# Gate products of the seven-product FFN units: three of four quarters made by Pool instead of VectorE

## The chip, the core and the metric

The kernel runs on one core of a Trainium2 chip. The core has five engines that run their own instruction streams and meet at semaphores: TensorE (PE, with its weight loads shown apart as PEld), VectorE (DVE), ScalarE (ACT), GpSimd (POOL, called Pool here) and SyncE (SP), which here only issues transfers. The metric is the device time of one execution in microseconds.

## The reference

The program is a decoder trunk of two residual layers over 256 tokens of width 1024, in float32. Each layer has a mixer (layer 0: pooling and differential attention; layer 1: convolution and block attention) and then a SwiGLU FFN of inner width 2816:

```python
hn = rms_norm(h, norm_ffn_g[layer])
h = h + (jax.nn.silu(hn @ ffn_w_gate[layer]) * (hn @ ffn_w_up[layer])) @ ffn_w_down[layer]
```

The product that the change touches is the `*` in this line: silu of the gate half times the up half.

## The kernel before

Every matrix product is made of three: each float32 weight slab (128 x 2048) is split into a rounded high part (ScalarE, line 684 or 972, into `w_hi`) and a remainder (VectorE, line 1135, `next_lo`, into `w_lo`), so each slab costs one 2048-column pass on ScalarE and one on VectorE. TensorE takes the slabs in a fixed order that is written out by hand, as are the orders on all other engines.

The FFN's inner width is cut into 11 chunks of 256. Chunks 2 to 9 are taken in pairs, at a = 2, 4, 6, 8 in both layers. Such a pair is a *unit*: its gate and up products, for two halves of the tokens, are made with seven block products instead of eight (a scheme like Strassen's). A unit's result comes in four quarters of 128 x 512, of which the left 256 columns are gate values and the right 256 are up values. Quarters 0, 2 and 3 are finished by a VectorE addition (`seven_add`, line 1677) and lie in SBUF, in `work` or `early`; quarter 1 stays in PSUM (`bank`). For each quarter j:

- ScalarE takes the silu of the left half (`seven_silu`, line 1024) into one of two temporaries in `early`, by turns;
- the *gate product* multiplies it with the right half (`seven_gate`, line 1684) and counts `act_ready`;
- TensorE transposes the product (`turn`, line 2251), in the middle of its stream of products: `turn(a, 0)` halfway through product t4, `turn(a, 1)` after it, `turn(a, 2)` between two halves of a down projection, `turn(a, 3)` halfway through product t3 of the next unit (or in the pair of products that follows the last unit);
- ScalarE (`seven_hi`, line 1031) and VectorE (`seven_act_lo`, line 1692) split the transposed tile, and the down projection uses it (lines 1794 to 1796).

Four of the weight blocks that a unit multiplies are sums or differences of blocks. VectorE makes two of them (`block_add`, line 1599, two SBUF operands of 128 x 2048), for the next unit while this one runs. The other two are made by transfers that add into what is there, issued on Pool's queue: `add_third` (line 641) and `add_fourth` (line 649), each behind a wait for the tiles involved. Besides these, Pool only makes a few constants at the start and the powers of the norms (line 659).

The hand-written order of VectorE in a unit that leads to another one (`leads`: a = 2, 4, 6) is `seven(a)` in `ffn_dve`; a = 8 takes the other branch, and in layer 0 ends in a mixed form (`ends_mixed`), in which the last transpose stands inside a pair of other products.

Of the kernel before, what the change touches and what calls it, by code (L numbers as in the profile page):

```python
# [37 lines left out]
ALU = mybir.AluOpType  # L38
# [25 lines left out]
NCH = 11  # L64
SEVEN_AT = ((2, 4, 6, 8), (2, 4, 6, 8))
# [128 lines left out]
def trunk(nc, x, x_cols, norm_mix_g, norm_ffn_g, norm_final_g, params_in, slabs, out):  # L194
# [32 lines left out]
    def seven_no(l, i):  # L227

        return len(SEVEN_AT[0]) * l + SEVEN_AT[l].index(i)

    def ends_mixed(l, a):

        return l == 0 and a == NCH - 3
# [6 lines left out]
    with ctx:  # L240
# [3 lines left out]
        def sem(name):  # L244
            return ctx.enter_context(nc.semaphore(name))
# [54 lines left out]
        bank = ctx.enter_context(nc.psum_tensor("bank", [P, 8, 512], F32))  # L300
# [21 lines left out]
        def piece(s, c0, c1):  # L322

            if loads[s][0] in WHOLE:
                return slabs[s, :].rearrange("(p c) -> p c", p=P)[:, c0:c1]
            return slabs[s, P * c0:P * c1].rearrange("(p c) -> p c", p=P)
# [13 lines left out]
        seven_out = (sum_b, sum_c[:, 0:256], sum_a, sum_d)  # L340
        seven_tmp = [xn[:, HALFD + 256 * j:HALFD + 256 * j + 256] for j in range(2)]
# [101 lines left out]
        silu_done = sem("silu_done")  # L443
        act_ready = sem("act_ready")
# [19 lines left out]
        def raw_of(r, c=slice(0, SLAB)):  # L464

            if r in LENT:
                return sixth_raw[LENT.index(r)][:, c]
            return spare[:, c] if r == SPARE else early[:, c] if r == EARLY else raw[:, r, c]
# [136 lines left out]
        @block.gpsimd  # L605
        def _(pool):
            made = [0]

            def step(ins):

                made[0] += 1
                ins.then_inc(consts, 1)
                pool.wait_ge(consts, made[0])

            step(nc.gpsimd.memset(power[:, :], -0.5))
            step(nc.gpsimd.memset(ident[:, :], 0.0))
            step(nc.gpsimd.affine_select(out=ident[:, :], in_=ident[:, :], compare_op=ALU.not_equal, fill=1.0,
                                         base=0, pattern=[[-1, P]], channel_multiplier=1))
            assert made[0] == IDENT_MADE
            step(nc.gpsimd.tensor_copy(ident_b[:, :], ident[:, :]))  # L620
            step(nc.gpsimd.memset(mask_b[:, :, :], 0.0))

            step(nc.gpsimd.affine_select(out=mask_b[:, :, :], in_=mask_b[:, :, :], compare_op=ALU.is_ge, fill=NEG,
                                         base=0, pattern=[[0, 4], [-1, P]], channel_multiplier=1))
            pool.wait_ge(cols_lo, KC)


            step(nc.gpsimd.memset(u_in[:, :, 0:UPAD], 0.0))
            for g, w in enumerate(POOL_WINDOWS):
                r = slice(64 * (g % 2), 64 * (g % 2) + 64)  # L630
                step(nc.gpsimd.memset(per_count[r, g // 2, :], 1.0 / w))
                for t in range(w - 1):
                    step(nc.gpsimd.memset(per_count[r, g // 2, t:t + 1], 1.0 / (t + 1)))
            assert made[0] == CONSTS_MADE

            def add_third(l, a):

                y, made = place["raw", l, a][1]
                n = [key for key, _, _ in loads].index(("block", l, a + 1, 1))
                pool.wait_ge(raw_loaded[y], made)  # L640
                nc.gpsimd.dma_start(raw_of(y), piece(n, 0, SLAB), accum_op=ALU.add).then_inc(third_added, 16)

            def add_fourth(l, a):

                x = place["raw", l, a][0][0]
                n = [key for key, _, _ in loads].index(("block", l, a, 1))
                pool.wait_ge(lo_ready, place["t2", l, a] + 1)
                pool.wait_ge(block_sum, len(SUMS) * seven_no(l, a) + 2)
                nc.gpsimd.dma_start(raw_of(x), piece(n, 0, SLAB), accum_op=ALU.add).then_inc(fourth_added, 16)

            for n, (kind, a, b) in enumerate(POWS):
                pool.wait_ge(pow_asked, n + 1)
                if kind == "norm":
                    o, i, e = rstd[:, b:b + 1], meansq[:, b:b + 1], power[:, 0:1]
                elif kind == "head":
                    o, i, e = osq[:, :], osq[:, :], power[:, :]
                else:
                    o, i, e = rstd[:, 2:4], meansq[:, 2:4], power[:, 0:2]
                nc.gpsimd.tensor_tensor(o, i, e, ALU.pow).then_inc(pow_done, 1)
                if (kind, a, b) in (("norm", 1, 1), ("norm", 3, 1)):  # L660
                    for unit in SEVEN_AT[a // 2]:
                        add_third(a // 2, unit)
                        add_fourth(a // 2, unit)


        @block.scalar
# [454 lines left out]
        def _(dve):  # L1121
            V = nc.vector
# [430 lines left out]
            def ffn_dve(l):  # L1553
                U = 2 * NCH * l
# [121 lines left out]
                    o, b = ((sum_b, 6), (sum_a, 5), (sum_d, 6))[m]  # L1676
                    V.tensor_tensor(o, bank[:, b, :], o, ALU.add).then_inc(seven_added, 1)

                def seven_gate(a, j):

                    n = U + 2 * a + j + 1
                    both = bank[:, 4, :] if j == 1 else seven_out[j]
                    dve.wait_ge(silu_done, n)
                    V.tensor_tensor(seven_out[j][:, 0:256], seven_tmp[j % 2], both[:, 256:512], ALU.mult)\
                        .then_inc(act_ready, 1)

                def seven_act_lo(a, j):
# [6 lines left out]
                def seven(a):  # L1694

                    follows, leads = a - 2 in SEVEN_AT[l], a + 2 in SEVEN_AT[l]
                    next_lo()
                    if follows:
                        seven_act_lo(a - 2, 2)
                        seven_act_lo(a - 2, 3)  # L1700
                    next_lo(4)
                    seven_add(a, 0)
                    next_lo()
                    seven_gate(a, 0)
                    if leads:
                        next_lo()
                    seven_add(a, 1)
                    seven_gate(a, 1)
                    seven_act_lo(a, 0)
                    seven_gate(a, 2)  # L1710
                    if leads:
                        block_add(a + 2, 0)
                        seven_act_lo(a, 1)
                        seven_add(a, 2)
                        next_lo(2)
                        seven_gate(a, 3)
                        block_add(a + 2, 1)
                        return
                    seven_act_lo(a, 1)
                    seven_add(a, 2)  # L1720
                    next_lo()
                    seven_act_lo(a, 2)
                    seven_gate(a, 3)
                    next_lo()
                    if not ends_mixed(l, a):
                        next_lo()
                    seven_act_lo(a, 3)
# [714 lines left out]
```

## Time and profile before

| what | value |
|---|---|
| median of 3 runs | 555.76 us (555.61 to 555.80) |
| the profiled execution's own time | 555.24 us |
| its span | 553.4 us |
| granted TensorE clock | 9 (90% or more of full speed) in all 40 slices |
| TensorE busy | 546.6 us |
| VectorE busy | 473.7 us, 564 instructions |
| ScalarE busy | 348.6 us |
| Pool busy | 29.1 us, 70 instructions |

The profile is one execution. Its span runs from the first to the last recorded instruction; the execution's own time is 1.8 us longer. The time per engine says how much of the span the engine had an instruction in progress; it does not say who was waited for. That is read from the waits of TensorE and from the timeline around the places where it takes another engine's result.

### The profile page before, as it was taken

The page shows a single profiled execution, that of the slowest core. Times are in us where ns is not written, and L with a number is a line of the kernel's source. Part 1 is how long each engine was busy: PE and PEld are TensorE (multiplying, and loading weights), DVE is VectorE, ACT ScalarE, POOL GpSimd, SP SyncE. Part 2 cuts the span into 40 slices and gives each one's busy share as a digit, 9 for nine tenths or more (in the row PEclk, how much of TensorE's full clock was granted, in tenths as well). Part 3 has the DMA queues.
Part 4 walks back from the last instruction along what each step waited for, and adds up shares of the span by engine and source line. Part 5 has one row for each costly group of instructions (what it writes and reads, how often), then busy time and mean ns, then how long its engine had stood idle before and what let it go on. Part 6 is the DMA issues. An engine that isn't in the chain of part 4 may idle for free.

```text
span 553.4 us, 7378 instructions
## 1 busy us (share of the span) xinstructions
PE 546.6 (99%) x2802; PEld 461.5 (83%) x2805; DVE 473.7 (86%) x564; ACT 348.6 (63%) x475; POOL 29.1 (5%) x70
## 2 busy tenths in 40 slices
PE   9999999999999999999999999999999999999996
PEld 8899978888888888888888888888888888888885
DVE  5679996799989989878798998977989898998765
ACT  6787664664768486655666366636666676748524
POOL 1200001101010010000000000001010101000000
PEclk9999999999999999999999999999999999999999
DMA  8995545854979989674369422409779797988102
GB/s 294 408 408 201 195 152 202 275 133 124 284 282 237 366 168 393 174 290 170 147 257 359 170 77 77 152 6 313 290 175 342 223 299 261 245 354 222 45 0 76
DMA packets 33011, 122.42 MB, mean 221 GB/s; under 512 B 3792, under 2 KB 4944, under 8 KB 30928
## 3 DMA queue, kind: packets, MB, share of 16 engines
q1 hardware_dynamic: 30528, 105.04, 50.0%
q0 software_dynamic: 2304, 16.78, 16.0%
q8 instruction: 22, 0.36, 0.3%
q10 hardware_dynamic: 144, 0.14, 0.1%
q14 instruction: 13, 0.11, 0.1%
HBM read 120.89 MB, written 1.05 MB: 220 GB/s over the span
## 4 chain that ended last, share of the span: by engine, by line
PE 99%; DVE 0%; issue 0%; DVEq 0%; ACT 0%; ACTq 0%
PE bank L1794 16%; PE bank L1796 16%; PE bank L1795 16%; PE bank L2268 9%; PE bank L2267 9%; PE bank L2272 9%; PE bank L1905 4%; PE bank L2239 3%; PE bank L1908 2%; PE bank L2244 1%; PE bank L1855 1%; PE bank L1858 1%; PE bank L2251 1%; PE bank L1851 1%; PE bank L1877 1%; PE bank L1997 1%
## 5 line engine op out<-in xcount | busy, mean ns | idle before, releaser
L1135 DVE TENSOR_TENSOR w_lo<-raw,w_hi 128x2048 fp32r<-128x2048 f32 (+2 forms) x71 | 156.2, 2211 | 20.3 <-ACT w_hi L684 19.8
L684 ACT ACTIVATE w_hi<-raw 128x2048 fp32r<-128x2048 f32 (+2 forms) x66 | 120.8, 1846 | 4.6 <-DMA raw<-in_slabs 2.4
L1794 PE MATMUL bank<-w_lo,yT_hi 128*128 128x512 f32 (+1 forms) x226 | 90.6, 401 | 0.0
L1796 PE MATMUL bank<-w_hi,yT_lo 128*128 128x512 f32 (+1 forms) x226 | 87.9, 389 | 0.0
L1795 PE MATMUL bank<-w_hi,yT_hi 128*128 128x512 f32 (+1 forms) x226 | 87.7, 388 | 0.0
L1135 DVE TENSOR_TENSOR w_lo<-sixth_raw,w_hi 128x2048 fp32r<-128x2048 f32 x22 | 50.3, 2286 | 5.7 <-ACT w_hi L684 5.7
L2267 PE MATMUL bank<-w_hi,forms_hi 128*128 128x512 f32 x128 | 50.4, 393 | 0.0
L1794 PEld LDWEIGHTS bank<-w_lo,yT_hi 128*128 128x128 f32 x226 | 42.5, 188 | 8.9 <-DVE yT_lo L1692 1.3
L1796 PEld LDWEIGHTS bank<-w_hi,yT_lo 128*128 128x128 f32 x226 | 42.4, 188 | 9.0
L2268 PE MATMUL bank<-w_hi,forms_lo 128*128 128x512 f32 x128 | 49.9, 390 | 0.0
L1795 PEld LDWEIGHTS bank<-w_hi,yT_hi 128*128 128x128 f32 x226 | 42.6, 188 | 7.5
L1794 PE MATMUL bank<-w_lo,xT 128*128 128x512 f32 (+1 forms) x104 | 39.7, 382 | 0.0
L1796 PE MATMUL bank<-w_hi,xT 128*128 128x512 f32 (+1 forms) x104 | 38.9, 374 | 0.0
L1795 PE MATMUL bank<-w_hi,xT 128*128 128x512 f32 (+1 forms) x104 | 38.8, 373 | 0.0
L2267 PE MATMUL bank<-w_hi,xT 128*128 128x512 f32 x96 | 38.3, 399 | 0.0
L2268 PE MATMUL bank<-w_hi,xT 128*128 128x512 f32 x96 | 37.5, 391 | 0.0
L2272 PE MATMUL bank<-w_lo,forms_hi 128*128 128x512 f32 x128 | 34.2, 389 | 0.0
L1014 ACT ACTIVATE work<-bank 128x512 f32<-128x512 f32 x16 | 9.6, 598 | 30.2 <-PE bank L2272 30.2
L2272 PEld LDWEIGHTS bank<-w_lo,forms_hi 128*128 128x128 f32 x128 | 24.0, 188 | 5.1
L2268 PEld LDWEIGHTS bank<-w_hi,forms_lo 128*128 128x128 f32 x128 | 24.1, 188 | 4.8
L2267 PEld LDWEIGHTS bank<-w_hi,forms_hi 128*128 128x128 f32 x128 | 24.0, 188 | 4.8
L1135 DVE TENSOR_TENSOR w_lo<-spare,w_hi 128x2048 fp32r<-128x2048 f32 x12 | 27.4, 2283 | 0.0
(288 smaller groups left out, 1137.4 us busy)
## 6 DMA issues: line engine op xcount, KB each, us to landing
raw<-in_slabs SPq DMA_DIRECT2D x146, 512.0 KB, 8.8
sixth_raw<-in_slabs SPq DMA_DIRECT2D x28, 512.0 KB, 12.2
sixth_raw<-in_slabs POOLq DMA_DIRECT2D x6, 1024.0 KB, 11.6
spare<-in_slabs SPq DMA_DIRECT2D x12, 512.0 KB, 4.6
raw<-in_slabs POOLq DMA_DIRECT2D x6, 1024.0 KB, 8.7
spare<-in_slabs POOLq DMA_DIRECT2D x4, 1024.0 KB, 11.4
raw<-in_slabs SPq DMA_DIRECT2D x5, 256.0 KB, 4.4
h<-in_x SPq DMA_DIRECT2D x2, 512.0 KB, 7.5
```

The lines of the kernel that those rows point to most:

```text
L684: A(w_of(s, c), raw_of(r, c), ACT.Copy).then_inc(hi_ready, 1)
L1014: A(o, bank[:, 4, :], ACT.Copy).then_inc(seven_copied, 1)
L1135: V.tensor_tensor(w_of(s, c, 1), raw_of(preps[s][0], c), w_of(s, c).bitcast(F32), ALU.subtract).then_inc(lo_ready, 1)
L1794: T.matmul(o, st_hi, mv_lo, start=first, stop=False, skip_group_check=onto)
L1795: T.matmul(o, st_hi, mv_hi, start=False, stop=False, skip_group_check=onto)
L1796: return T.matmul(o, st_lo, mv_hi, start=False, stop=last, skip_group_check=onto)
L1905: T.matmul(bank[:, b, :], hi, xT[:, k, :, :, :], start=k == 0, stop=False)
L1908: last = T.matmul(bank[:, b, 0:SEQ], lo, xT_hi[:, :, k, :], start=False, stop=k == KC - 1)
L2239: T.matmul(bank[:, b + m, :], hi, xT[:, k, :, :, :], start=k == 0, stop=False)
L2267: T.matmul(bank[:, b, :], hi[:, k, :], w1, start=not onto and k == 0, stop=False, skip_group_check=onto)
L2268: T.matmul(bank[:, b, :], lo[:, k, :], w1, start=False, stop=False, skip_group_check=onto)
L2272: last = T.matmul(bank[:, b, :], hi[:, k, :], w2, start=False, stop=k == n - 1, skip_group_check=onto)
```

## The change

Pool makes the gate products of quarters 0, 2 and 3 (`gate`, new lines 651 to 658). VectorE keeps that of quarter 1, whose up half lies in PSUM (`second_gate`). Pool's stream in each FFN becomes: the third transfer of the first unit, then for each unit its fourth transfer, the third transfer of the next unit, and the three gate products. `second_gate` now also waits for quarter 0's product, and Pool's product of quarter 2 for quarter 1's, so that `act_ready` counts in order.

```diff
+            def gate(l, a, j):
+
+                n = 2 * NCH * l + 2 * a + j
+                pool.wait_ge(silu_done, n + 1)
+                if j == 2:
+                    pool.wait_ge(act_ready, n)
+                nc.gpsimd.tensor_tensor(seven_out[j][:, 0:256], seven_tmp[j % 2], seven_out[j][:, 256:512], ALU.mult)\
+                    .then_inc(act_ready, 1)
+
...
                 if (kind, a, b) in (("norm", 1, 1), ("norm", 3, 1)):
+                    add_third(a // 2, SEVEN_AT[a // 2][0])
                     for unit in SEVEN_AT[a // 2]:
-                        add_third(a // 2, unit)
                         add_fourth(a // 2, unit)
+                        if unit + 2 in SEVEN_AT[a // 2]:
+                            add_third(a // 2, unit + 2)
+                        for quarter in (0, 2, 3):
+                            gate(a // 2, unit, quarter)
...
-                def seven_gate(a, j):
-
-                    n = U + 2 * a + j + 1
-                    both = bank[:, 4, :] if j == 1 else seven_out[j]
-                    dve.wait_ge(silu_done, n)
-                    V.tensor_tensor(seven_out[j][:, 0:256], seven_tmp[j % 2], both[:, 256:512], ALU.mult)\
+                def second_gate(a):
+
+                    n = U + 2 * a + 1
+                    dve.wait_ge(silu_done, n + 1)
+                    dve.wait_ge(act_ready, n)
+                    V.tensor_tensor(seven_out[1][:, 0:256], seven_tmp[1], bank[:, 4, 256:512], ALU.mult)\
                         .then_inc(act_ready, 1)
...
                     seven_add(a, 0)
                     next_lo()
-                    seven_gate(a, 0)
                     if leads:
                         next_lo()
                     seven_add(a, 1)
-                    seven_gate(a, 1)
+                    second_gate(a)
                     seven_act_lo(a, 0)
-                    seven_gate(a, 2)
                     if leads:
                         block_add(a + 2, 0)
                         seven_act_lo(a, 1)
                         seven_add(a, 2)
                         next_lo(2)
-                        seven_gate(a, 3)
                         block_add(a + 2, 1)
                         return
...
                     seven_act_lo(a, 2)
-                    seven_gate(a, 3)
                     next_lo()
```

On VectorE, unit a = 2 of layer 0, before the change; `work<-early,work` is a gate product (quarter 0, then 2), `spare<-spare,raw` the block sum:

```order
L1684 TENSOR_TENSOR work<-early,work 128x256 [waits silu_done]
L1135 TENSOR_TENSOR w_lo<-spare,w_hi 128x2048 [waits hi_ready]
L1677 TENSOR_TENSOR work<-bank,work 128x512 [waits slab_used]
L1684 TENSOR_TENSOR work<-early,bank 128x256 [waits silu_done]
L1692 TENSOR_TENSOR yT_lo<-bank,yT_hi 128x256 [waits at_hi]
L1684 TENSOR_TENSOR work<-early,work 128x256 [waits silu_done]
L1599 TENSOR_TENSOR spare<-spare,raw 128x2048 [waits third_added,lo_ready,raw_loaded5]
L1692 TENSOR_TENSOR yT_lo<-bank,yT_hi 128x256 [waits at_hi]
L1677 TENSOR_TENSOR early<-bank,early 128x512 [waits slab_used]
```

The same place after it:

```order
L1148 TENSOR_TENSOR w_lo<-spare,w_hi 128x2048 [waits hi_ready]
L1690 TENSOR_TENSOR work<-bank,work 128x512 [waits slab_used]
L1697 TENSOR_TENSOR work<-early,bank 128x256 [waits act_ready,silu_done]
L1705 TENSOR_TENSOR yT_lo<-bank,yT_hi 128x256 [waits at_hi]
L1612 TENSOR_TENSOR spare<-spare,raw 128x2048 [waits third_added,lo_ready,raw_loaded5]
L1705 TENSOR_TENSOR yT_lo<-bank,yT_hi 128x256 [waits at_hi]
L1690 TENSOR_TENSOR early<-bank,early 128x512 [waits slab_used]
```

The products of quarters 0 and 2 are gone: the split of a slab now stands right behind the one before it, and the block sum right behind the first `yT_lo`. The remaining product waits for `act_ready` as well.

On Pool, before the change, between the norms of layer 0 and the third unit; these are all transfers:

```order
L649 DMA sixth_raw<-in_slabs 128x2048 [waits block_sum,lo_ready]
L641 DMA raw<-in_slabs 128x2048 [waits raw_loaded3]
L649 DMA spare<-in_slabs 128x2048 [waits block_sum,lo_ready]
L641 DMA sixth_raw<-in_slabs 128x2048 [waits raw_loaded8]
L649 DMA raw<-in_slabs 128x2048 [waits block_sum,lo_ready]
```

And after it, the same stretch with the gate products of unit 2:

```order
L649 DMA sixth_raw<-in_slabs 128x2048 [waits block_sum,lo_ready]
L641 DMA raw<-in_slabs 128x2048 [waits raw_loaded3]
L657 TENSOR_TENSOR work<-early,work 128x256 [waits silu_done]
L657 TENSOR_TENSOR work<-early,work 128x256 [waits act_ready,silu_done]
L657 TENSOR_TENSOR early<-early 128x256 [waits silu_done]
L649 DMA spare<-in_slabs 128x2048 [waits block_sum,lo_ready]
L641 DMA sixth_raw<-in_slabs 128x2048 [waits raw_loaded8]
```

The transfers keep their order among each other. The three products stand between the third transfer for unit 4 and the fourth for unit 4.

## Rows read from the trace of the kernel before

**Rows 1.** Page, part 1: engine, busy us, share of the span, instructions.

```profile
PE 546.6 (99%) x2802; PEld 461.5 (83%) x2805; DVE 473.7 (86%) x564; ACT 348.6 (63%) x475; POOL 29.1 (5%) x70
```

**Rows 2.** Page, part 4: shares of the span on the chain that ended last.

```profile
PE 99%; DVE 0%; issue 0%; DVEq 0%; ACT 0%; ACTq 0%
```

**Rows 3.** Waits of TensorE weight loads: line, waited for, total us, times, longest.

```profile
PEld bank L1794 <- DVE yT_lo L1692: 1.3, 6, 0.2
```

**Rows 4.** VectorE gate line, quarters 0 and 2, then 3: min/median/max ns, first to last start.

```profile
L1684 DVE TENSOR_TENSOR work<-early,work x16: 411/416/421, 149.1 to 518.7; 128x256 f32<-128x256 f32 x16
...
L1684 DVE TENSOR_TENSOR early<-early x8: 414/417/420, 160.8 to 524.2; 128x256 f32<-128x256 f32 x8
```

**Rows 5.** Timeline, ScalarE silus 0, 2 and 3, unit 2, layer 0: start us, length us.

```profile
147.00 0.42 ACT L1024 ACTIVATE early<-work 128x256 f32<-128x256 f32 x1 [1.00 <-DVE work L1677]
...
152.34 0.42 ACT L1024 ACTIVATE early<-work 128x256 f32<-128x256 f32 x1
...
157.93 0.41 ACT L1024 ACTIVATE early<-early 128x256 f32<-128x256 f32 x1
```

**Rows 6.** Timeline, TensorE transposes of quarters 0, 2 and 3, same unit.

```profile
151.55 0.38 PE L2251 MATMUL bank<-ident,work 128*128 128x128 f32 x2
...
155.24 0.38 PE L2251 MATMUL bank<-ident,work 128*128 128x128 f32 x2
...
163.20 0.38 PE L2251 MATMUL bank<-ident,early 128*128 128x128 f32 x2
```

**Rows 7.** Timeline, VectorE, same unit; idle time before in brackets.

```profile
146.89 2.28 DVE L1135 TENSOR_TENSOR w_lo<-raw,w_hi 128x2048 fp32r<-128x2048 f32 x1
...
151.62 0.68 DVE L1677 TENSOR_TENSOR work<-bank,work 128x512 f32<-128x512 f32 x1
152.22 0.41 DVE L1684 TENSOR_TENSOR work<-early,bank 128x256 f32<-128x256 f32 x1
152.55 0.42 DVE L1692 TENSOR_TENSOR yT_lo<-bank,yT_hi 128x256 fp32r<-128x256 f32 x1
...
153.22 2.29 DVE L1599 TENSOR_TENSOR spare<-spare,raw 128x2048 f32<-128x2048 f32 x1
...
158.55 2.29 DVE L1135 TENSOR_TENSOR w_lo<-spare,w_hi 128x2048 fp32r<-128x2048 f32 x1
...
161.09 2.29 DVE L1599 TENSOR_TENSOR raw<-raw,spare 128x2048 f32<-128x2048 f32 x1
164.92 2.29 DVE L1135 TENSOR_TENSOR w_lo<-sixth_raw,w_hi 128x2048 fp32r<-128x2048 f32 x1 [1.55 <-ACT w_hi L684]
```

**Rows 8.** Groups on Pool: xcount | busy us, mean ns of one.

```profile
L659 POOL TENSOR_TENSOR osq<-osq,power 128x4 f32<-128x4 f32 x3 | 3.0, 1013 | 53.9 <-DVE osq L1336 53.9
...
L623 POOL TENSOR_SCALAR_AFFINE_SELECT mask_b<-mask_b 128x512 bf16<-128x512 bf16 x1 | 0.6, 634 | 0.1
...
L620 POOL CAST ident_b<-ident 128x128 bf16<-128x128 f32 x1 | 0.3, 289 | 0.1
```

**Rows 9.** Timeline, a Pool memset, and VectorE beside it.

```profile
20.19 0.30 POOL L631 MEMSET per_count<- 64x256 f32 x1
...
19.60 1.22 DVE L1135 TENSOR_TENSOR w_lo<-raw,w_hi 128x1024 fp32r<-128x1024 f32 x1
```

**Rows 10.** Timeline, last unit of layer 0: silu 3, VectorE, transpose of quarter 3.

```profile
250.79 0.40 ACT L1024 ACTIVATE early<-early 128x256 f32<-128x256 f32 x1
...
250.95 0.42 DVE L1692 TENSOR_TENSOR yT_lo<-bank,yT_hi 128x256 fp32r<-128x256 f32 x1
...
251.62 2.29 DVE L1135 TENSOR_TENSOR w_lo<-raw,w_hi 128x2048 fp32r<-128x2048 f32 x1
...
252.66 0.38 PE L2251 MATMUL bank<-ident,early 128*128 128x128 f32 x2
```

**Rows 11.** Timeline, last unit of layer 1: silu 3, transpose of quarter 3.

```profile
523.75 0.40 ACT L1024 ACTIVATE early<-early 128x256 f32<-128x256 f32 x1
...
528.34 0.38 PE L2251 MATMUL bank<-ident,early 128*128 128x128 f32 x2
```

## The prediction

> **What bounds the kernel now.** I read the busy times first: TensorE works 546.6 us of a span of 553.4 us [rows 1]. The chain that ended last confirms it: 99% of it is TensorE [rows 2]. So nothing that VectorE, ScalarE or Pool does counts unless TensorE waits for it. In the waits of TensorE's weight loads the largest entry in the FFN stages is 1.3 us in six waits, for the remainder `yT_lo` that VectorE makes of a transposed quarter, 0.2 us each at most [rows 3]. That entry is all that a faster VectorE could return. The rest of the question is whether the products that move to Pool now come too late for the transposes that take them. That is read from the timeline of one unit: end of each silu [rows 5], start of the transpose [rows 6], and what VectorE does between [rows 7].
>
> **What leaves VectorE.** Three products in each of eight units, 24 in all (16 and 8 [rows 4]), at 0.416 us. An instruction here starts 0.08 us before the one ahead of it has ended (the addition at 151.62 lasts to 152.30, the next starts at 152.22 [rows 7]), so each frees 0.34 us: 24 x 0.34 = 8.2 us of VectorE. On the path that sets the end this is worth nothing. The six waits of [rows 3] stand behind a split that itself waited 1.55 us for ScalarE (the row at 164.92 [rows 7]); ScalarE in turn waits for TensorE there. A VectorE that is free earlier only waits longer at that row. Gain: 0.
>
> **What Pool adds.** 24 products of 128 x 256 with two operands in SBUF. No such instruction is in this trace. Nearest rows: a one-operand cast of 128 x 128 took 0.29 us, a one-operand pass of 128 x 512 took 0.63 us, a power of 128 x 4 took 1.01 us [rows 8]. The product reads 2 x 256 elements per partition, as many as the second of these, so I take 0.63 us and keep 0.29 and 1.01 as ends. The Trainium skill (GPSIMD Engine Reference, section on performance versus the Vector engine) has an addition of two 2048-column operands at 4497 ns; a 256-column one would by that be estimated at 0.56 us. By it the sum below would be about 0.9 us smaller.
>
> **Does the product come in time?** In unit 2 the silus end at 147.42, 152.76 and 158.34 [rows 5]; the transposes start at 151.55, 155.24 and 163.20 [rows 6]. The room is 4.13, 2.48 and 4.86 us. In the last units the third silu leaves less in layer 0: it ends at 251.19 and the transpose stands at 252.66, 1.47 us [rows 10]; in layer 1 it is 524.15 to 528.34, 4.19 us [rows 11]. A product of 0.63 us, or even 1.01, with two hops of 0.04 us (the addition ends at 152.30, the silu behind it starts at 152.34 [rows 5, 7]) fits everywhere. If Pool ran beside VectorE undisturbed, the change would move the time by nothing.
>
> **The unknown: Pool reading SBUF while VectorE reads two operands.** The trace has Pool's memsets beside a VectorE split, and both keep their length (0.30 us beside 1.22 us [rows 9]), but a memset reads nothing. No row has Pool reading two operands while VectorE reads two. The cost is bounded by 0 (they run side by side) and by a wait for a whole VectorE instruction, 2.28 us for a split or 2.29 us for a block sum [rows 7]. No row lies near either end. I take the upper end, on this kernel's arithmetic: a split moves 2048 columns in 2.28 us, 1.1 ns a column for two operands, one split behind the other, and leaves little idle time to a second reader.
>
> The Trainium skill (SBUF — State Buffer, on who interferes with whom) states that a VectorE instruction with two SBUF inputs contends with a Pool instruction that reads SBUF, and that the pair of ports they share is locked for a whole instruction. By it the sum is the one below; by free running it would be 0. No run here shows it yet.
>
> **The sum, unit 2, one after the other.** Silu 0 ends at 147.42, while a split runs to 149.17 (146.89 + 2.28 [rows 7]). Pool's product takes 149.17 to 149.80. The next split follows to 152.08, the addition to 152.68 (start 152.00), the remaining VectorE product to 153.01, `yT_lo` to 153.35, and the block sum starts at 153.27 and ends at 155.56 (lengths 2.28, 0.68, 0.41, 0.42, 2.29 [rows 7], each starting 0.08 early). Silu 2 needs the addition: 152.72 to 153.14. Pool must see two semaphores for its second product and arrives at about 153.2 to 153.3, together with the block sum. If the block sum is ahead, the product runs 155.56 to 156.19, and the transpose due at 155.24 starts at 156.24: TensorE stands 1.00 us. If instead the first product does not get in between the two splits, it runs 151.37 to 152.00 and the transpose due at 151.55 is 0.5 us late, and the second product then costs another 0.5: the same 1.0. Product 3 waits for a split at most (or, if it never gets between, for the block sum that ends at 163.4, when everything else is 1 us late too) and has 4.86 us. So 1.0 us for each of the six units that lead to another: 6.0 us.
>
> Last units: product 2 finds VectorE on short instructions with a PSUM operand; no wait. Product 3 in layer 0 is asked for at 251.23. With the old product gone, a split starts at 250.95 + 0.42 - 0.08 = 251.29 and ends at 253.58 [rows 10]. Behind it the product ends at 254.21, and the transpose due at 252.66 starts at 254.25: 1.6 us. In layer 1 the room of 4.19 us covers one split.
>
> VectorE itself loses 3 x 0.63 and wins 3 x 0.34 us a unit, 0.9 us net; the 1.55 us of idle time at 164.92 [rows 7] hides this. Pool's next fourth transfer stands behind the third product; it waits for the block sum that ended at 163.38 [rows 7], long after, so its queue is not held up by more than the block sum moves.
>
> Sum: 6.0 + 1.6 = 7.6 us. On the profiled execution's 555.24 us that is 562.8 us; the median of the runs is 0.52 us above that execution, so the forecast is 563.4 us. With 0.29 or 1.01 us for a product, which enters twice in a unit, a unit costs 0.3 or 1.8 us; my range for this case is 560 to 566 us.
>
> **Rivals.**
> - *Side by side.* Pool's products take about 0.6 us and no transpose is late: 555.8 us (555.3 to 556.3). For it: all rooms above are at least 1.47 us. Against it: VectorE reads two operands in most of the time that the products fall in.
> - *One after the other, but Pool first.* At the block sum the two arrive within 0.1 us. If Pool wins, the block sum moves by 0.63 us and TensorE sees nothing; the last unit of layer 0 may still cost 1.6 us: 555.8 to 557.4 us.
> - *A slow product.* From 2.4 us on, quarter 2 is late in every unit even side by side, because its room is 2.48 us. At 3.0 us: 0.6 us in eight units and 1.6 us once: 6.4 us, 562.2 us. Against it: three times the nearest row.
> - *The freed VectorE pays.* If the six waits of [rows 3] vanish, 1.3 us less: 554.5 us. Against it: the split ahead of them waits for ScalarE.
>
> **How the numbers follow.** One after the other with VectorE first: 0.47. Side by side: 0.33. Pool first: 0.12, of which 0.07 with the 1.6 us. Slow product: 0.05. Faster: 0.03. No change means within 0.2%, 1.1 us, about what a measurement of this kernel can tell. Slower: 0.47 + 0.07 + 0.05 = 0.59; same 0.33 + 0.05 = 0.38; faster 0.03. The range runs from side by side to the upper end of the likeliest: 555.2 to 566 us.
>
> **What would show it.** In the profile after: Pool's 24 products, their start against the end of the silu, and which VectorE row ends just before each; the waits of TensorE for Pool at the transposes of quarter 2 (six near 1 us) and one near 1.6 us near 253 us; the split at 164.92 still waiting for ScalarE. The forecast is wrong if products start within 0.1 us of their silu while a split or block sum is running and last under 1.4 us, or if TensorE has no wait at the transposes.

## The result, and the profile after

The changed kernel takes 559.38 us (559.09 to 559.57, 4 runs) against 555.68 us (555.15 to 555.80, 4 runs) of the kernel before: a ratio of 1.0063 [1.0051, 1.0075], 3.7 us slower. That is the direction and the range that the prediction gave, and half of the size: 7.6 us had been forecast. The profiled execution after took 559.38 us with a span of 557.5 us.

The page of the changed kernel, part 1 (to set beside [rows 1]) and the start of part 4 (beside [rows 2]):

```profile
PE 548.4 (98%) x2802; PEld 461.4 (83%) x2805; DVE 476.2 (85%) x540; ACT 349.0 (63%) x475; POOL 67.1 (12%) x94
...
PE 74%; DVE 13%; DMA 6%; ACT 4%; issue 2%; POOL 1%; SPq 0%; DVEq 0%; ACTq 0%; POOLq 0%
```

VectorE has 24 instructions fewer and is busy 2.5 us *longer*: the other instructions on it became longer. The chain of waits, 99% TensorE before, now runs through VectorE, DMA and ScalarE too. The waits of TensorE's weight loads in the changed kernel (line, waited for, total us, times, longest) say where the end was set; the first row answers to [rows 3]:

```profile
PEld bank L1803 <- DVE yT_lo L1705: 1.8, 8, 0.2
PEld bank L2260 <- DVE work L1697: 1.7, 2, 1.0
PEld bank L2260 <- POOL early L657: 1.6, 1, 1.6
```

Line 2260 is the transpose of a quarter. It waits once for Pool's product, 1.6 us, and twice for VectorE's product of quarter 1, 1.7 us. To place the loss, I took the start of the first weight load of each of the 32 transposes in the profile after, less its start before, and noted where this difference grows:

| place | growth, us | what TensorE waited for there |
|---|---|---|
| before the first unit | 0.62 | the start-up; it is 0.19 to 0.92 longer than in this one profile of before in every profile that follows, and not the change's |
| layer 0, a = 4, quarter 1 | 0.63 + 0.14 | VectorE's product |
| layer 0, a = 8, quarter 3 | 1.64 | Pool's product |
| layer 1, a = 6, quarter 1 | 0.93 + 0.11 | VectorE's product |
| the other transposes | 0.05 at most | |

Without the start-up this is 3.5 us, beside 3.7 us between the medians. The six waits of 1.0 us for quarter 2, which were 6.0 of the 7.6 us forecast, are not there at all.

**The unit of the prediction (layer 0, a = 2).** Timeline of Pool in the changed kernel (start us, length us, instruction, idle time before and its releaser): the products of quarters 0, 2 and 3, and the fourth transfer.

```profile
148.13 2.26 POOL L657 TENSOR_TENSOR work<-early,work 128x256 f32<-128x256 f32 x1 [12.34 <-ACT early L1037]
153.67 0.74 POOL L657 TENSOR_TENSOR work<-early,work 128x256 f32<-128x256 f32 x1 [3.28 <-ACT early L1037]
159.03 1.25 POOL L657 TENSOR_TENSOR early<-early 128x256 f32<-128x256 f32 x1 [4.63 <-ACT early L1037]
165.28 0.92 POOL L649 DMA_DIRECT2D spare<-in_slabs  x1 [4.99 <-DVE raw L1612]
```

Timeline of VectorE in the same stretch, to be read against [rows 7]:

```profile
147.51 2.28 DVE L1148 TENSOR_TENSOR w_lo<-raw,w_hi 128x2048 fp32r<-128x2048 f32 x1
149.89 2.65 DVE L1148 TENSOR_TENSOR w_lo<-spare,w_hi 128x2048 fp32r<-128x2048 f32 x1
...
153.72 2.83 DVE L1612 TENSOR_TENSOR spare<-spare,raw 128x2048 f32<-128x2048 f32 x1
...
159.61 2.82 DVE L1148 TENSOR_TENSOR w_lo<-spare,w_hi 128x2048 fp32r<-128x2048 f32 x1
162.35 2.28 DVE L1612 TENSOR_TENSOR raw<-raw,spare 128x2048 f32<-128x2048 f32 x1
165.54 2.29 DVE L1148 TENSOR_TENSOR w_lo<-sixth_raw,w_hi 128x2048 fp32r<-128x2048 f32 x1 [0.91 <-ACT w_hi L697]
```

The first product starts while a split runs (147.51 to 149.79) and ends at 150.39, 0.60 us behind the split's end; it is recorded as 2.26 us long because the record includes its wait. The split that follows it is stretched from 2.28 to 2.65 us. So the two engines go one after the other, as forecast. At the second product the roles are the other way: Pool starts at 153.67, the block sum at 153.72. Pool takes 0.74 us, and the block sum, 2.29 us in [rows 7], takes 2.83. The transpose of quarter 2 is not late. This is so in all six units that lead to another, with Pool 0.05 or 0.06 us ahead.

**The last unit of layer 0**, same view, to be read against [rows 10]: Pool's product of quarter 3, the split beside it, and the transpose.

```profile
252.71 2.87 POOL L657 TENSOR_TENSOR early<-early 128x256 f32<-128x256 f32 x1 [4.75 <-ACT early L1037]
...
252.72 2.28 DVE L1148 TENSOR_TENSOR w_lo<-raw,w_hi 128x2048 fp32r<-128x2048 f32 x1
...
255.64 0.44 PE L2260 MATMUL bank<-ident,early 128*128 128x128 f32 x2 [1.38 <-POOL early L657]
```

Here the split kept its 2.28 us and the product was done 0.58 us behind it: the step that the prediction put at 1.6 us.

**The step that the forecast lacked**: layer 0, a = 4, quarter 1, whose product had stayed on VectorE. ScalarE, VectorE and TensorE in the timeline:

```profile
174.78 1.92 ACT L985 ACTIVATE w_hi<-spare 128x2048 fp32r<-128x2048 f32 x1 [1.76 <-DMA spare<-in_slabs]
...
182.07 2.64 DVE L1148 TENSOR_TENSOR w_lo<-raw,w_hi 128x2048 fp32r<-128x2048 f32 x1
...
185.23 0.41 DVE L1697 TENSOR_TENSOR work<-early,bank 128x256 f32<-128x256 f32 x1
...
185.70 0.44 PE L2260 MATMUL bank<-ident,work 128*128 128x128 f32 x2 [0.24 <-DVE work L1697]
```

The same place in the profile of before:

```profile
163.99 0.89 POOL L649 DMA_DIRECT2D spare<-in_slabs  x1 [28.85 <-DVE raw L1599]
...
172.33 1.93 ACT L972 ACTIVATE w_hi<-spare 128x2048 fp32r<-128x2048 f32 x1
...
183.15 0.41 DVE L1684 TENSOR_TENSOR work<-early,bank 128x256 f32<-128x256 f32 x1
...
184.65 0.38 PE L2251 MATMUL bank<-ident,work 128*128 128x128 f32 x2
```

ScalarE waited 1.76 us for the transfer into `spare`: the fourth transfer issued in the unit before, at 165.28 on Pool. In the profile of before it found this tile ready, but only just: the transfer had landed at 172.30. VectorE's product of quarter 1 ended 0.86 us ahead of its transpose before, and now TensorE waits for it. Without the start-up the product comes 1.46 us later than before; 1.24 us of this stood already at the addition ahead of the two splits, behind the late tile, and the rest is Pool's product of quarter 0 between the splits (2.64 us instead of 2.29).

So three things were to be tested: that the delay comes from two readers (and not from moving instructions to Pool as such), that the order at the block sum is worth the missing 6 us, and that the late transfer by itself makes the waits at quarter 1.

### The profile page after: what moved, and what is told of

It reads as the page before. It is cut to its first block, busy times and chain, and to the rows that moved or that the text cites. A ratio compares the mean times of both kernels' runs of the same rounds, so it can differ in the third digit from the quotient of the medians.

```text
span 557.5 us, 7394 instructions
## 1 busy us (share of the span) xinstructions
PE 548.4 (98%) x2802; PEld 461.4 (83%) x2805; DVE 476.2 (85%) x540; ACT 349.0 (63%) x475; POOL 67.1 (12%) x94
## 4 chain that ended last, share of the span: by engine, by line
PE 74%; DVE 13%; DMA 6%; ACT 4%; issue 2%; POOL 1%; SPq 0%; DVEq 0%; ACTq 0%; POOLq 0%
PE bank L1803 14%; PE bank L1805 13%; PE bank L1804 13%; DVE w_lo L1148 7%; PE bank L2277 4%; PE bank L2276 4%; PE bank L2281 4%; PE bank L1914 4%; DMA spare<-in_slabs 3%; ACT w_hi L697 3%; DMA raw<-in_slabs 2%; PE bank L2248 2%; PE bank L1917 2%; DVE raw L1612 1%; PE bank L1860 1%
## 5 line engine op out<-in xcount | busy, mean ns | idle before, releaser
L1148 DVE TENSOR_TENSOR w_lo<-raw,w_hi 128x2048 fp32r<-128x2048 f32 (+2 forms) x71 | 159.8, 2262 | 19.7 <-ACT w_hi L697 17.7
L657 POOL TENSOR_TENSOR work<-early,work 128x256 f32<-128x256 f32 x16 | 23.9, 1497 | 126.3 <-ACT early L1037 126.3
L1148 DVE TENSOR_TENSOR w_lo<-spare,w_hi 128x2048 fp32r<-128x2048 f32 x12 | 29.7, 2478 | 1.3 <-ACT w_hi L985 1.0
```

Source lines behind the costliest of these rows:

```text
L657: nc.gpsimd.tensor_tensor(seven_out[j][:, 0:256], seven_tmp[j % 2], seven_out[j][:, 256:512], ALU.mult)\
L1148: V.tensor_tensor(w_of(s, c, 1), raw_of(preps[s][0], c), w_of(s, c).bitcast(F32), ALU.subtract).then_inc(lo_ready, 1)
```

## The experiments

The twelve kernels ran in three groups, each beside runs of the kernel before on the same chip: 556.05 us for experiments 1, 2, 3 and 7, 556.11 us for 4, 5, 6 and 8, and 555.81 us for 9 to 12. "Steps" are growths of the transposes' starts against the profile of before, without the start-up.

**1. Pool writes, but reads nothing.** This kernel leaves the product out and fills the tile with a constant at the same place. The theory is that the wait belongs to the reading of SBUF; the rival is that Pool is just a slow place for this work (handover by semaphores, a queue).

```diff
-                nc.gpsimd.tensor_tensor(seven_out[j][:, 0:256], seven_tmp[j % 2], seven_out[j][:, 256:512], ALU.mult)\
-                    .then_inc(act_ready, 1)
+                nc.gpsimd.memset(seven_out[j][:, 0:256], 0.5).then_inc(act_ready, 1)
```

> The changed kernel with each of Pool's 24 products replaced by a memset of the same 128 x 256 tile: same place, same waits, same count, but Pool reads nothing (the product itself is left out). Theory 'reads exclude each other': the memset takes about 0.3 us right behind its silu whatever VectorE does, no split or block sum of VectorE is longer than 2.29 us, and the waits of TensorE at the transposes are gone: about 555.7 us, no change against before, or up to 0.3 us less. Rival 'any Pool instruction here costs' (its queue, its semaphores): the first and fourth quarter still take over 1.2 us and the time stays near 559.4 us.

Measured: 555.76 us, ratio 0.9997 [0.9988, 1.0006]. Timeline of Pool and VectorE at quarter 2, a = 2:

```profile
153.27 0.31 POOL L657 MEMSET work<- 128x256 f32 x1 [4.91 <-ACT early L1036]
...
153.30 2.28 DVE L1611 TENSOR_TENSOR spare<-spare,raw 128x2048 f32<-128x2048 f32 x1
```

The write is made beside the block sum; both keep their lengths, and so do all 24 (0.31 to 0.32 us) and all of VectorE's instructions around them. No transpose is late. The loss needs Pool to read. It also shows what a product on Pool that disturbed nobody would be worth: nothing, since the freed VectorE is not waited for.

**2. The second product always behind the start of the block sum.** Pool waits in addition for `yT_lo` of quarter 0, the instruction directly ahead of the block sum, so that the block sum starts first.

```diff
                 if j == 2:
                     pool.wait_ge(act_ready, n)
+                    if a + 2 in SEVEN_AT[l]:
+                        pool.wait_ge(at_lo, n - 1)
```

> The changed kernel, but Pool's product of quarter 2 also waits, in the six units that lead to another, for the yT_lo of quarter 0, so that VectorE's block sum has started when Pool asks. Theory 'reads exclude each other, whoever starts first': each of these products takes about 2.7 us instead of 0.74, the transpose of quarter 2 waits 0.7 to 0.9 us in each unit, 4 to 6 us more than the changed kernel: 563.5 to 565 us. Rival 'they share the reads': the product takes at most 1.5 us, no transpose waits, 559.4 us.

Measured: 562.2 us, ratio 1.0113 [1.0096, 1.0130]. Waits of the weight loads, and the timeline at quarter 2, a = 2:

```profile
PEld bank L2262 <- POOL work L659: 6.2, 6, 1.1
PEld bank L2262 <- POOL early L659: 1.6, 1, 1.6
```

```profile
153.29 2.28 DVE L1614 TENSOR_TENSOR spare<-spare,raw 128x2048 f32<-128x2048 f32 x1
...
153.54 2.62 POOL L659 TENSOR_TENSOR work<-early,work 128x256 f32<-128x256 f32 x1 [3.58 <-DVE yT_lo L1707]
...
156.21 0.44 PE L2262 MATMUL bank<-ident,work 128*128 128x128 f32 x2 [0.62 <-POOL work L659]
```

This is the forecast case: the block sum keeps 2.28 us, the product ends 0.59 us behind it, and the six steps are 1.01, 0.95, 0.97, 1.02, 0.95 and 1.08 us, of which 0.15 to 0.17 comes back at the transpose behind each. With the 1.64 us of the last unit the steps make 6.6 us; the medians are 6.2 us apart. The two steps at quarter 1 are absent here: TensorE's stands leave the fourth transfers 18.9 to 19.1 us to the next unit's first transpose, more than before. The mechanism and its price were right; which engine is ahead at this one place decides 3 us of the time. By the Trainium skill (SBUF — State Buffer, SBUF: two separate sides) the port pair is an exclusive lock that whoever starts first keeps for the whole instruction; experiment 1 against this one agrees, and so do 153.54 behind 153.29 here and 153.67 ahead of 153.72 after the change. By the recorded starts experiment 5 below does not, by 0.04 us, and in experiment 6 a product that is already waiting loses two turns.

**3. One product back on VectorE**, quarter 3 of the last unit of layer 0. Here and in experiments 4 to 6 and 9 to 11 a function lists the quarters whose product Pool makes, and VectorE makes the others at their old places:

```diff
+def on_pool(l, a):
+
+    return (0, 2) if (l, a) == (0, 8) else (0, 2, 3)
...
-                        for quarter in (0, 2, 3):
+                        for quarter in on_pool(a // 2, unit):
```

> The changed kernel with one product, quarter 3 of the last unit of layer 0, back on VectorE ahead of the split. If its wait behind the split is what TensorE pays 1.64 us for at 255 us, the time falls by 1.6 us, to 557.8 us. If the lost time only shifts to a later wait, it stays within 0.5 us of 559.4.

Measured: 557.95 us, ratio 1.0028 [1.0016, 1.0039]. The step of 1.64 us is gone, and nothing comes in its place. What is left, 1.9 us between the medians, are the two places at quarter 1: 0.84 + 0.10 and 0.71 + 0.12 us.

**4, 5, 6. One quarter alone on Pool** (`return (0,)`, `(2,)`, `(3,)`).

> Only the product of quarter 0 on Pool, quarters 2 and 3 on VectorE as before. It falls into two splits back to back. 'Reads exclude each other': Pool's product takes 2.25 us, the second split 2.65 us. If the waits at the transpose of quarter 1 come from this lengthened split alone, two waits of 0.6 and 0.9 us remain: 557.3 us. If they need the later fourth transfer as well, which is on time here, TensorE waits at most 0.3 us: 555.7 to 556.2 us.

> Only the product of quarter 2 on Pool. It takes 0.74 us ahead of the block sum, which grows to 2.83 us. VectorE loses 0.55 us and wins 0.34 us a unit; no transpose waits. The fourth transfer is about 0.2 us later. 555.7 us, within 0.5 us of before. If the lengthened block sum is what makes the transfer late and that alone causes the two waits, 557.2 us.

> Only the product of quarter 3 on Pool. In layer 0 the last unit keeps its 1.6 us wait behind the split; the other units wait for nothing by room alone: 557.3 us if the pieces add up. The fourth transfer should be 0.2 us later at most. If 1.6 us does not appear, the product came ahead of the split and the wait needs the other moves: 555.8 us.

Measured: quarter 0 alone 556.23 us, 1.0004 [0.9995, 1.0013]; quarter 2 alone 559.44 us, 1.0056 [1.0041, 1.0072]; quarter 3 alone 559.99 us, 1.0073 [1.0059, 1.0087]. One product, of quarter 2 or 3, costs as much as all three, which no sum over the parts gives. Quarter 2 alone, timeline of a = 2:

```profile
153.53 2.92 POOL L662 TENSOR_TENSOR work<-early,work 128x256 f32<-128x256 f32 x1 [17.69 <-ACT early L1042]
...
153.58 2.28 DVE L1617 TENSOR_TENSOR spare<-spare,raw 128x2048 f32<-128x2048 f32 x1
```

Pool starts *ahead* of the block sum and yet comes behind it; this is so in five of the six leading units (in the sixth it starts 0.26 us behind). The lead is 0.040 to 0.043 us in these five; after the change, where Pool came first, it is 0.056 to 0.058 us. So this near-tie alone does not show that the order depends on anything but the arrival: if Pool claims its turn some 0.05 us behind its recorded start, both outcomes follow. No run separates this from an effect of what Pool did before. The six steps are 0.72 to 0.81 us. Quarter 3 alone, same view:

```profile
156.57 2.28 DVE L1153 TENSOR_TENSOR w_lo<-raw,w_hi 128x2048 fp32r<-128x2048 f32 x1
158.76 2.29 DVE L1153 TENSOR_TENSOR w_lo<-spare,w_hi 128x2048 fp32r<-128x2048 f32 x1
160.97 2.29 DVE L1617 TENSOR_TENSOR raw<-raw,spare 128x2048 f32<-128x2048 f32 x1
...
158.63 5.22 POOL L662 TENSOR_TENSOR early<-early 128x256 f32<-128x256 f32 x1 [23.27 <-ACT early L1042]
```

The product waits through the rest of one split, a whole split and a whole block sum, and ends at 163.85, 0.59 us behind the last. After the change the same product got in behind the first split. It is late for its transpose by 0.72 to 0.82 us in six units, and by 1.64 us in the last of layer 0. So a Pool instruction that is already waiting when a VectorE instruction ends does not always get the turn. Here a lead of 0.13 to 0.22 us on the second split was not enough, where 0.06 us was enough at the same place in experiment 2, 2.4 us behind another product. What the two losing kernels share is that this product is the first that Pool makes since it issued its transfers, 17.6 to 25 us earlier. That alone does not decide it: after the change quarter 0's product is the first, 12 to 13 us behind the transfers, and it gets its turn between two splits in all six leading units (148.13 above), and so it does alone on Pool in experiment 4.

With quarter 0 alone the profiled execution has steps of 0.69, 0.09 and 0.20 us, all at quarter 1, and took 556.85 us; the median over ten runs does not show them. The largest step stands behind a fourth transfer that was issued only 0.2 us later than before but took 9.96 us to land instead of 8.31.

**7. The kernel before, with the fourth transfer alone made late.** A write of Pool's own, 0.63 us long, stands ahead of each fourth transfer; all products stay on VectorE.

```diff
                 pool.wait_ge(block_sum, len(SUMS) * seven_no(l, a) + 2)
+                step(nc.gpsimd.memset(delay[:, :], 0.0))
                 nc.gpsimd.dma_start(raw_of(x), piece(n, 0, SLAB), accum_op=ALU.add).then_inc(fourth_added, 16)
```

> The kernel before, with a Pool memset of about 0.65 us put ahead of each fourth transfer; all products stay on VectorE. Theory 'the two waits at the transpose of quarter 1 need the late transfer and the lengthened split together': ScalarE waits 1 to 2 us for these transfers, the room of 0.8 us at that transpose shrinks, but TensorE waits at most 0.4 us in the two units: 555.7 to 556.5 us. Rival 'the late transfer alone does it': two waits of 0.6 and 0.9 us as in the changed kernel, 557.2 us. Rival 'the transfer has nothing to do with it': no waits, 555.7 us, and ScalarE does not wait.

Measured: 558.15 us, ratio 1.0043 [1.0030, 1.0057]. Waits of the weight loads and of ScalarE, then the timeline:

```profile
PEld bank L2253 <- DVE work L1686: 2.0, 3, 0.9
...
ACT w_hi L974 <- DMA spare<-in_slabs: 3.3, 2, 2.2
```

```profile
164.81 0.63 POOL L650 MEMSET delay<- 128x640 bf16 x1 [28.38 <-DVE raw L1601]
165.82 0.89 POOL L651 DMA_DIRECT2D spare<-in_slabs  x1 [0.38 <-POOL delay L650]
...
175.18 1.92 ACT L974 ACTIVATE w_hi<-spare 128x2048 fp32r<-128x2048 f32 x1 [2.18 <-DMA spare<-in_slabs]
...
185.89 0.44 PE L2253 MATMUL bank<-ident,work 128*128 128x128 f32 x2 [0.49 <-DVE work L1686]
```

I had expected 0.4 us at most, and it is 2.1 us by the medians. The steps are 0.87 and 0.75 us at the two places of the change (layer 0, a = 4, and layer 1, a = 6, quarter 1), and 0.06 to 0.19 us at three more. ScalarE waits for the landing in all eight units, 0.92 to 2.18 us each, as after the change (0.28 to 2.09 us); before, it did in two, 0.20 and 1.11 us, and for 0.11 us in a third. With no product on Pool, late transfers alone make the second loss. The dose is somewhat larger than the change's: the block sums come later too, and the fourth transfers are issued 16.8 to 17.2 us ahead of the next unit's first transpose, against 17.2 to 17.7 us after the change.

What sets these two of the six leading units apart is that their fourth transfers took longest: 9.48 and 9.41 us from issue to landing after the change and 9.33 and 9.29 us here, the others 7.9 to 8.6 us. After the change they landed 8.2 and 7.9 us ahead of their unit's first transpose, those of the other four 9.0 to 9.6 us. At layer 1, a = 6 it was 9.43 us before, at layer 0, a = 4 only 8.31 us. In experiment 9 it was 8.34 us at layer 0, a = 4, and there is no step there. So at that place a longer transfer is 1.2 us of the later landing after the change, and the later issue 0.65 us. The length there lies between 8.0 and 10.0 us over all the profiles; what sets it is not shown. The room that a late landing uses up is the distance from the end of quarter 1's product to its transpose: 0.75 to 0.86 us in five leading units of the kernel before and 0.27 us in the sixth (layer 1, a = 6), where the growth is indeed largest after the change.

**8. The kernel before, with one swap.** `yT_lo` of quarter 2 goes ahead of the split behind which the six waits of [rows 3] stand.

```diff
+                    if follows:
+                        seven_act_lo(a - 2, 2)
                     next_lo()
                     if follows:
-                        seven_act_lo(a - 2, 2)
                         seven_act_lo(a - 2, 3)
```

> The kernel before, with one change in VectorE's order: in the units that follow another, the yT_lo of quarter 2 stands ahead of the split for which VectorE waits 1.55 us, instead of behind it. The six waits of TensorE for yT_lo (0.17 us each beyond the normal step) should go: about 1.0 us less, 554.7 us. If these waits are set by ScalarE's part of the chain alone, no change: 555.7 us.

Measured: 555.43 us, ratio 0.9989 [0.9980, 0.9997]. The row of [rows 3] is gone from the waits. This kernel is faster than both, by 0.7 us on the one before, half of the 1.3 us of those waits: five of the six units behind them start 0.08 to 0.10 us earlier.

**9. Quarters 0 and 3 on Pool, quarter 2 on VectorE** (`return (0, 3)`).

> Quarters 0 and 3 on Pool, quarter 2 back on VectorE. The block sum keeps its 2.28 us. If the late fourth transfer sets the two waits at the transpose of quarter 1, and each stretched VectorE instruction (0.37 to 0.55 us) moves it, the transfer is 0.2 to 0.5 us earlier than in the changed kernel and the waits shrink to about 0.4 and 0.7 us; the 1.6 us in the last unit of layer 0 stays: 558.3 to 559 us. If quarter 3 loses every handover as when it is alone, 0.5 us in each of six units instead: 560 us.

Measured: 557.96 us, ratio 1.0031 [1.0018, 1.0043]. Two steps: 1.64 us in the last unit of layer 0 and 0.52 us at quarter 1 of layer 1, a = 6, together as much as the 2.15 us between the medians. With quarter 0's product ahead of it, quarter 3's no longer makes the six waits that it made alone.

**10. A small product ahead of the only one.** Quarter 3 alone as in experiment 6, and at the silu of quarter 2, some 5 us earlier, a Pool product of 128 x 1 that nobody uses.

```diff
+                        pool.wait_ge(silu_done, 2 * NCH * (a // 2) + 2 * unit + 3)
+                        step(nc.gpsimd.tensor_tensor(warm[:, :], power[:, 0:1], power[:, 0:1], ALU.mult))
                         for quarter in on_pool(a // 2, unit):
```

> Only quarter 3 on Pool, and a 128 x 1 product of constants on Pool about 5 us ahead of it. If Pool loses the handover because its product is the first one since a transfer, quarter 3 now takes 0.7 to 1.4 us as in the changed kernel, the six waits of 0.75 us go and 1.6 us in the last unit of layer 0 stays: 557.5 to 558 us. If the handover goes by the timing against VectorE alone, quarter 3 still takes 5.2 us: 560 us.

Measured: 559.74 us, ratio 1.0066 [1.0051, 1.0081]. Timeline of a = 2:

```profile
153.60 0.45 POOL L682 TENSOR_TENSOR warm<-power 128x1 f32<-128x1 f32 x1 [17.91 <-ACT early L1045]
159.32 2.89 POOL L663 TENSOR_TENSOR early<-early 128x256 f32<-128x256 f32 x1 [5.27 <-ACT early L1045]
...
159.33 2.28 DVE L1156 TENSOR_TENSOR w_lo<-spare,w_hi 128x2048 fp32r<-128x2048 f32 x1
161.53 2.83 DVE L1620 TENSOR_TENSOR raw<-raw,spare 128x2048 f32<-128x2048 f32 x1
```

The product that took 5.2 us now takes 2.89 (in one unit 1.26): it gets the turn behind the split, and the block sum is the one that is stretched. The six waits at quarter 3 are gone. So what Pool did before can matter, but this does not prove that the first product after a transfer loses its turn: with the small product the large one starts level with a split, not 0.22 us ahead of a split's end. The time did not fall with the waits. The profile has 0.2 us more a unit, spread over many of TensorE's instructions at less than 0.01 us each, without a recorded wait and at a granted clock of 1.00; its cause stays open.

**11 and 12. A repair that was none.** Kernel 11 is experiment 3 with the swap of experiment 8, and with the second split of a unit moved behind `yT_lo` of quarter 0, so that no split stands right behind Pool's first product. Kernel 12 is the kernel before with these two moves and no product on Pool.

```diff
                     next_lo()
                     seven_gate(a, 0)
-                    if leads:
-                        next_lo()
                     seven_add(a, 1)
                     seven_gate(a, 1)
...
                     seven_gate(a, 2)
                     if leads:
+                        next_lo()
                         block_add(a + 2, 0)
```

> The changed kernel with three repairs in VectorE's order: quarter 3 of the last unit of layer 0 is made there; in the six leading units the second of the two splits back to back stands behind the yT_lo of quarter 0 instead of ahead of quarter 1's product; and the yT_lo of quarter 2 ahead of the first split of the next unit. If the late transfer costs only through the room at the transpose of quarter 1, which grows by about 2.2 us, all waits of the changed kernel are gone: 555.5 to 556 us, no slower than before. If there is a further loss, 557 us or more.

> The kernel before with the last two of these repairs, all products on VectorE. The six waits for yT_lo go, and a late transfer no longer reaches TensorE: 0.6 to 1.0 us less than before, 555.1 us. If the moved split delays the block sum and so the fourth transfer, no gain: 556 us.

Measured: 564.17 us, 1.0147 [1.0131, 1.0162], and 563.92 us, 1.0142 [1.0127, 1.0157]. The loss is the move's, since kernel 12 has it with VectorE's own products. Waits of the weight loads in kernel 12, and VectorE and TensorE in its timeline:

```profile
PEld bank L1794 <- DVE yT_lo L1692: 9.2, 6, 1.5
```

```profile
153.97 2.29 DVE L1135 TENSOR_TENSOR w_lo<-spare,w_hi 128x2048 fp32r<-128x2048 f32 x1
156.35 2.29 DVE L1599 TENSOR_TENSOR spare<-spare,raw 128x2048 f32<-128x2048 f32 x1
158.56 0.42 DVE L1692 TENSOR_TENSOR yT_lo<-bank,yT_hi 128x256 fp32r<-128x256 f32 x1
...
159.03 0.49 PE L1794 MATMUL bank<-w_lo,yT_hi 128*128 128x512 f32 x1 [1.10 <-DVE yT_lo L1692]
```

The same two instructions before:

```profile
155.42 0.42 DVE L1692 TENSOR_TENSOR yT_lo<-bank,yT_hi 128x256 fp32r<-128x256 f32 x1
...
156.84 0.39 PE L1794 MATMUL bank<-w_lo,yT_hi 128*128 128x512 f32 x1
```

The moved split at 153.97 delays the block sum, and the `yT_lo` of quarter 1 stands right behind the block sum. It ended at 155.84 before, 1.0 us ahead of the product that waits for it; now it ends at 158.98, 2.2 us later without the start-up of 0.92 us, and the steps there are 1.41 to 1.44 us in each of the six units. In kernel 11 Pool's product of quarter 2 also meets the moved split, starts 0.01 us behind it and is 0.65 us late for its transpose; the step behind `yT_lo` is then about 0.8 us. The 1.55 us of idle time in [rows 7] was no room for such a move: it lies behind the second block sum, and it is the first that came late.

## Where the prediction was right, and where it was wrong

**Right.** The gain of a freed VectorE is nothing (experiment 1: 0.9997 with all 24 products gone from VectorE). Pool's product and VectorE's two-operand instructions go one after the other, and only if Pool reads (1 against 2). The last unit of layer 0 costs a split plus a product: 1.6 us forecast, 1.64 measured, and removing that one product takes it away (3). VectorE's own loss at [rows 7] is hidden: the split there still waits 0.91 us for ScalarE, where it waited 1.55.

**Where it was wrong: the 6.0 us.** The step "if the block sum is ahead, ... TensorE stands 1.00 us", for each of six units. The prediction saw that both arrive within 0.1 us, and then took one order without a reason for it. Pool was ahead in all six, so this term was 0, and the rival *Pool first*, given 0.12, describes this place. Experiment 2 turns the order round and gives the forecast price, 0.95 to 1.08 us. A tie like this deserved an even chance, and its margin could have been worked out closer: both sides start at the end of the same addition, so their order hangs only on ScalarE's 0.42 us and Pool's start behind it, against two VectorE instructions of 0.41 and 0.42 us [rows 7].

**Where it was wrong: a term that was missing.** "Its queue is not held up by more than the block sum moves" was true and taken for harmless. The second block sum ended 0.5 to 1.1 us later against the next unit's first transpose, and the fourth transfer behind it was issued 17.2 to 17.7 us ahead of that transpose instead of 17.9 to 18.4. ScalarE, which had waited for the tile in two units of eight (and for 0.11 us in a third), waited for it in all eight, and quarter 1 had 0.27 to 0.86 us of room, which the prediction did not work out; its product was not moved. This cost 1.8 us, at the two places where the transfer also took longest. Experiment 7 has the waits with no product on Pool, 2.0 us of steps. The rival *Pool first* at 555.8 to 557.4 us lacked it too, so none of the cases held 559.4 us with its reason; that the range held it, between the cases, was luck.

**The range did not follow from its own sum.** With 0.29 or 1.01 us for a product, 0.3 or 1.8 us in each of six units and 1.3 or 2.0 us in the last unit of layer 0 make about 3 or 13 us: 559 to 568 us, and not the 560 to 566 us that stand there.

**The price of a product.** Undisturbed it took 0.74 us (153.67); 0.63 had been taken, between 0.29 and 1.01. By the Trainium skill (GPSIMD Engine Reference, Performance versus the Vector engine) it was estimated at 0.56 us; the trace is 0.18 us above that. Behind a VectorE instruction it ends 0.58 to 0.60 us after that instruction's end.

**What stays open**: what decides the turn between two VectorE instructions that follow each other directly, when Pool waits already. Experiment 6 beside 2 and 10 shows that the recorded lead alone does not decide it and that what Pool did before can matter, and no more; experiment 5 may be a matter of 0.02 us.

## What to carry to other kernels

Moving an instruction off an engine that nobody waits for gains nothing, and the move is priced by what it does to the neighbours: list every instruction that becomes later, the issue of a transfer too, and work out the room of each consumer behind it, also of those the change doesn't touch. Where two engines that exclude each other arrive within a tenth of a microsecond, price both orders at equal chances. Test such a move as a whole and in parts: here quarter 2 or quarter 3 alone cost as much as all three, since the turn between the two engines went another way where Pool made no other product before.

## What the hardware showed that was not expected

- A Pool product of 128 x 256 with two SBUF operands is recorded with lengths from 0.74 to 5.3 us: the record includes its wait for VectorE. A VectorE instruction that waits for Pool is recorded longer too (2.28 to 2.65, 2.82 or 2.83 us). No idle time is shown for either.
- A waiting Pool product can lose two turns in a row to VectorE instructions that follow each other directly (5.22 us in experiment 6), and an instruction of Pool that is recorded as starting 0.04 us earlier can still come second (experiment 5), where 0.06 us earlier came first after the change.
- A write of 0.63 us ahead of each adding transfer of 1 MB became up to 2.18 us of waiting on ScalarE, at a place where it had waited none (experiment 7). The block sum ahead of that transfer ended 0.7 us later as well, so the issue stood 1.2 us later, and the transfer took 9.33 us instead of 8.31.
